# Second attention: exponentials of a sample by groups, a gap of prompt work at its end, and an earlier start of its loads

### Which function is being tuned?

```python
def fox_attention(q, k, v, Fq, Fk, q_pos, k_pos):
    # per block of queries; F is the cumulative sum of the log forget gates
    s = jnp.einsum('bqhd,bkhd->bhqk', qb, k).astype(jnp.float32) * (Dh ** -0.5)
    s = s + Fqb[..., :, None] - FkT[:, :, None, :]
    s = jnp.where((k_pos[None, :] <= qpb[:, None])[None, None], s, -jnp.inf)
    p = jax.nn.softmax(s, axis=-1).astype(v.dtype)
    return jnp.einsum('bhqk,bkhd->bqhd', p, v)

past_k = cache_k[page_table].reshape(DB, past_len, H_FOX, DH)
past_v = cache_v[page_table].reshape(DB, past_len, H_FOX, DH)
```

### What was edited?

The exponentials of a sample become units of their own, `be`, one for each group of pages. The first one stands behind `bn` with a weight of 8, so that the merged list puts prompt units between it and the first `bt`; the others stand behind the `bt` of the group before, with no weight. The turn of a prompt tile's output, `u`, moves from behind its weighting to behind the first `t` of the next tile. The `t` of the two sample-memory tiles get the weight 3000. The page numbers are loaded and clamped in `queries` and kept in a tile that `attend_b` reads. The first small loads and the gates of the first two groups are issued by ScalarE; SyncE begins with the pages, and clears the old semaphores at its end.

```diff
 def prompt_units():
     ...
-            units += [(("t", n, s, r), 110 * min(4, blocks - 4 * r)) for s, r in groups_of(n)]
+            turns = [(("t", n, s, r), 3000 if mem_s(n) else 110 * min(4, blocks - 4 * r)) for s, r in groups_of(n)]
+            units += turns[:1]
+            if n > 0 and not mem_s(n - 1):
+                units.append((("u", n - 1), 120))
+            units += turns[1:]
     ...
             units.append((("v", n), 220 * blocks))
-            if not mem_s(n):
-                units.append((("u", n), 120))
 def page_units():
-        units = [(("bs", 0, x), 4) for x in range(NG)] + [(("bn", 0), 0.5)]
+        units = [(("bs", 0, x), 4) for x in range(NG)] + [(("bn", 0), 0.5), (("be", 0, 0), 8)]
         for b in range(DB):
             for x in range(NG):
                 units.append((("bt", b, x), 0.5))
+                if x + 1 < NG:
+                    units.append((("be", b, x + 1), 0))
     ...
             if b + 1 < DB:
-                units.append((("bn", b + 1), 0.5))
+                units += [(("bn", b + 1), 0.5), (("be", b + 1, 0), 8)]
     ...
         def _(sp):
-            g.clear_old(sp)
-            sp.dma_start(ids[:], pages).then_inc(ids_in, 16)
-            sp.dma_start(k_new, kv_new[:, 0:NF]).then_inc(knew_in, 16)
-            sp.dma_start(krow[:], kv_rows[0, 0]).then_inc(krow_in, 16)
     ...
-            sp.wait_ge(ids_done, 1)
             for x in range(KS // GP):
                 load_k(0, x)
             sp.wait_ge(none_set, 2)
-            for x in range(0, 2 * FS, 2):
+            for x in range(2, 2 * FS, 2):
                 load_f(0, x)
     ...
+            g.clear_old(sp)
             sp.wait_ge(bo_done, DB)
     ...
             def turn_pages(u):
-                piece = [x < x1 for _, x1 in PIECES].index(True)
-                pe.wait_ge(bexp_done, len(PIECES) * b + piece + 1)
+                pe.wait_ge(bexp_done, NG * b + x + 1)
     ...
         def _(act):
+            act.dma_start(k_new, kv_new[:, 0:NF]).then_inc(knew_in, 16)
+            act.dma_start(krow[:], kv_rows[0, 0]).then_inc(krow_in, 16)
     ...
+            act.wait_ge(none_set, 1)
+            for n in range(PARTS):
+                act.dma_start(fg[32 * n:32 * n + H_FOX, 0], fg_in_dram[n, :, 0, 0:2 * W]).then_inc(f_in[0], 16)
     ...
-            def page_probs(b):
+            def page_probs(u):
+                _, b, x = u
                 act.wait_ge(bmax_done, b + 1)
                 need(act, sm_done, b)
-                for i, (x0, x1) in enumerate(PIECES):
-                    cols = sc[:, x0 * W:x1 * W if x1 < NG else KEYS + DS]
-                    nc.scalar.activation(cols, cols, ACT.Exp, bias=nm[:], accum_out=bsums[:, i:i + 1]).then_inc(
-                        bexp_done, 1)
+                cols = sc[:, x * W:x * W + W if x + 1 < NG else KEYS + DS]
+                nc.scalar.activation(cols, cols, ACT.Exp, bias=nm[:], accum_out=bsums[:, x:x + 1]).then_inc(bexp_done, 1)
     ...
-            dve.wait_ge(ids_in, 16)
-            V.tensor_scalar(ids[:], ids[:], 0, cache_k.shape[0] - 1, ALU.max, ALU.min).then_inc(ids_done, 1)
     ...
-                elif u[0] == "bt" and u[2] == NG // 2:
+                elif u[0] == "bt" and u[2] == NG - 1:
                     page_sums(u[1])
```

More of the change, by code:

```diff
@@ L1890, in ffn_down, with queries @@
     g.close()
-def queries(g, a, w, gain, w_f, b_f, pages, cache_f, t_in, q_t, logf_out, fgt, fg_out):
+def queries(g, a, w, gain, w_f, b_f, pages, page_ids, n_pages, cache_f, t_in, q_t, logf_out, fgt, fg_out):
     nc = g.nc
@@ L1953, in queries @@
      pages_in, f_done, hot_done, pp_done, pt_in, pt_done, off_in, off_done, lpt_in, lpt_done, fg_in, fg_done,
-     part_done, rest_of_part) = (
+     part_done, rest_of_part, page_ids_in, page_ids_done) = (
         g.sem(n) for n in (
@@ L1958, in queries @@
             "pages_in f_done hot_done pp_done pt_in pt_done off_in off_done lpt_in lpt_done fg_in fg_done "
-            "part_done rest_of_part").split())
+            "part_done rest_of_part page_ids_in page_ids_done").split())
     logf_stored = g.pool_sem("logf_stored")
@@ L1979, in _ @@
             sp.dma_start(ids[:], pages.broadcast_to([P, R])).then_inc(ids_in, 16)
+            sp.dma_start(page_ids[:], pages).then_inc(page_ids_in, 16)
             for dst, src in ((phys, t_in["phys"]), (later_pages, t_in["later_pages"]), (batch_sel, t_in["batch_sel"])):
@@ L1994, in _ @@
                 sp.wait_ge(fg_stored[s], 16 * 2 * PARTS * (H_FOX // HG // 2))
+            sp.wait_ge(page_ids_done, 1)
         @block.gpsimd
@@ L2207, in page_numbers @@
                 V.tensor_copy(idf[:], ids[:]).then_inc(f_done, 1)
+                dve.wait_ge(page_ids_in, 16)
+                V.tensor_scalar(page_ids[:], page_ids[:], 0, n_pages - 1, ALU.max, ALU.min).then_inc(page_ids_done, 1)
                 dve.wait_ge(f_done, 1)
@@ L2263, in queries, with attend_b @@
     g.close()
-def attend_b(g, q_t, kv, fgt, logf, pages, cache_k, cache_v, fg_in_dram, mem_k, mem_v, cache_mem_kt, cache_mem_v,
+def attend_b(g, q_t, kv, fgt, logf, ids, cache_k, cache_v, fg_in_dram, mem_k, mem_v, cache_mem_kt, cache_mem_v,
              t_in, cat):
@@ L2282, in attend_b @@
     VW = NF // G
-    PIECES = ((0, 1), (1, 3), (3, 5), (5, NG))
     MB = 4
@@ L2347, in attend_b @@
     qm = g.sb("qm", [P, 2, DB, H_MEM, DS])
-    ids = g.sb("ids", [1, DB * PAGES], I32)
     kr, vr = g.sb("kr", [P, KS, HP, PAGE]), g.sb("vr", [P, VS, NF])
@@ L2359, in attend_b @@
     gm, nm = g.sb("gm", [HT, NG + 1]), g.sb("nm", [HT, 1])
-    bsums, sm, rs = g.sb("bsums", [HT, len(PIECES)]), g.sb("sm", [HT, 1]), g.sb("rs", [HT, 1])
+    bsums, sm, rs = g.sb("bsums", [HT, NG]), g.sb("sm", [HT, 1]), g.sb("rs", [HT, 1])
     pt = g.sb("pt", [P, 2, GP + 1, HT])
@@ L2403, in attend_b @@
     vrow_in = [g.sem(f"vrow_in{s}") for s in range(2)]
-    (none_set, spread_set, ids_in, ids_done, tables_in, knew_in, krow_in, mk_s_in, mv_s_in, zeroed, f_turned, f_ready, k_turned, kn_ready, lfw_done,
+    (none_set, spread_set, tables_in, knew_in, krow_in, mk_s_in, mv_s_in, zeroed, f_turned, f_ready, k_turned, kn_ready, lfw_done,
      fn_in, fn_done, qc_ready, scores_in, biased, masked, max_done, exp_done, o_in, ot_ready, o_turned, rsum_done,
@@ L2407, in attend_b @@
      last_stored) = (g.sem(n) for n in (
-         "none_set spread_set ids_in ids_done tables_in knew_in krow_in mk_s_in mv_s_in zeroed f_turned f_ready k_turned kn_ready lfw_done "
+         "none_set spread_set tables_in knew_in krow_in mk_s_in mv_s_in zeroed f_turned f_ready k_turned kn_ready lfw_done "
          "fn_in fn_done qc_ready scores_in biased masked max_done exp_done o_in ot_ready o_turned rsum_done "
@@ L2439, in _ @@
         def _(sp):
-            g.clear_old(sp)
-            sp.dma_start(ids[:], pages).then_inc(ids_in, 16)
-            sp.dma_start(k_new, kv_new[:, 0:NF]).then_inc(knew_in, 16)
-            sp.dma_start(krow[:], kv_rows[0, 0]).then_inc(krow_in, 16)
-            for dst, src in ((lfn, logf[SEQ:SEQ + NS]), (later_new, t_in["later_new"]),
-                             (new_mask[0:H_FOX * DS], t_in["new_mask"]), (new_mask[H_FOX * DS:], t_in["new_mask"][0:HW])):
-                sp.dma_start(dst[:], src).then_inc(tables_in, 16)
             def load_f(b, x):
@@ L2456, in page_at @@
                     ids[0:1, b * PAGES + j:b * PAGES + j + 1], engines=[sp.engine], min_val=0,
-                    max_val=cache.shape[0] - 1, skip_runtime_bounds_check_because="DVE has clamped the page numbers"))
+                    max_val=cache.shape[0] - 1, skip_runtime_bounds_check_because="the stage before has clamped the page numbers"))
             def load_k(b, x):
@@ L2777, in _ @@
         def _(act):
+            act.dma_start(k_new, kv_new[:, 0:NF]).then_inc(knew_in, 16)
+            act.dma_start(krow[:], kv_rows[0, 0]).then_inc(krow_in, 16)
+            for dst, src in ((lfn, logf[SEQ:SEQ + NS]), (later_new, t_in["later_new"]),
+                             (new_mask[0:H_FOX * DS], t_in["new_mask"]), (new_mask[H_FOX * DS:], t_in["new_mask"][0:HW])):
+                act.dma_start(dst[:], src).then_inc(tables_in, 16)
+            act.wait_ge(none_set, 1)
+            for n in range(PARTS):
+                act.dma_start(fg[32 * n:32 * n + H_FOX, 0], fg_in_dram[n, :, 0, 0:2 * W]).then_inc(f_in[0], 16)
             act.wait_ge(k_turned, 1)
@@ L2853, in _ @@
                     probs_t(u)
-                elif u[0] == "bn":
-                    page_probs(u[1])
+                elif u[0] == "be":
+                    page_probs(u)
                 elif u[0] == "bt":
@@ L2952, in new_scores @@
                     wait_filled(dve, ("bt", b - 1, NG - 1))
-                need(dve, bexp_done, len(PIECES) * b)
+                need(dve, bexp_done, NG * b)
                 V.tensor_tensor_reduce(sc[:, KEYS:], g.ps[0:HT, bank_of(u), 0:DS], fn[:, b], 1.0, NEG, ALU.add, ALU.max,
@@ L2961, in page_sums @@
             def page_sums(b):
```

(8 more changed lines are left out.)

### What does the profiler show before the change?

The page is one execution under the profiler, slowest core; times in us unless marked ns, Lnnn a source line. Parts: engine busy times, 40 slices in busy tenths (PEclk is TensorE's granted clock), DMA queues, the critical chain, the costliest instruction groups (busy, mean ns, idle before and its releaser), DMA issues. The chain is left out here.

```text
span 3492.1 us, 52023 instructions
## 1 busy us (share of the span) xinstructions
PE 3121.0 (89%) x19505; PEld 2594.1 (74%) x19505; DVE 1315.0 (38%) x2470; ACT 986.0 (28%) x2077; POOL 337.8 (10%) x719
## 2 busy tenths in 40 slices
PE   6997869899999699989878888887598999996999
PEld 5886658899999588777773444444388999995887
DVE  3202655455555302220323444443154555554022
ACT  4312443223222202121223333333232222222020
POOL 0000210011111100000000111112200111111000
PEclk9998779999999899989989999999799999998999
DMA  5213443232232557641239998899632323325575
GB/s 196 94 74 106 153 165 115 97 103 84 94 102 65 208 205 284 239 165 49 80 91 328 335 342 301 300 336 357 255 115 98 103 79 100 102 65 196 215 273 203
DMA packets 206648, 599.99 MB, mean 172 GB/s; under 512 B 40753, under 2 KB 71858, under 8 KB 188290
## 3 DMA queue, kind: packets, MB, share of 16 engines
q1 hardware_dynamic: 170706, 490.58, 39.3%
q0 software_dynamic: 29280, 83.40, 7.5%
q10 hardware_dynamic: 6480, 23.60, 1.7%
HBM read 487.88 MB, written 109.59 MB: 171 GB/s over the span
## 5 line engine op out<-in xcount | busy, mean ns | idle before, releaser
L1637 PE MATMUL ps<-a_lo,ffn_up_w_hi 128*128 128x364 f32 (+1 forms) x2112 | 467.8, 330 | 8.5 <-DVE ffn_up_w_lo L1594 8.5
L1637 PE MATMUL ps<-a_hi,ffn_up_w_hi 128*128 128x364 f32 (+1 forms) x2112 | 467.3, 330 | 0.0
L1637 PE MATMUL ps<-a_hi,ffn_up_w_lo 128*128 128x364 f32 (+1 forms) x2112 | 467.0, 330 | 0.0
L1637 PEld LDWEIGHTS ps<-a_lo,ffn_up_w_hi 128*128 128x128 f32 x2112 | 367.8, 189 | 9.3 <-DVE ffn_up_w_lo L1594 9.3
L1637 PEld LDWEIGHTS ps<-a_hi,ffn_up_w_hi 128*128 128x128 f32 x2112 | 367.9, 189 | 0.0
L1637 PEld LDWEIGHTS ps<-a_hi,ffn_up_w_lo 128*128 128x128 f32 x2112 | 367.5, 188 | 0.0
L1883 PE MATMUL ps<-ffn_down_w_hi,ffn_down_y_lo 128*128 128x512 f32 x792 | 313.2, 395 | 60.4 <-DMA ffn_down_y_lo<-y_lo 55.1
L1884 PE MATMUL ps<-ffn_down_w_hi,ffn_down_y_hi 128*128 128x512 f32 x792 | 311.3, 393 | 0.0
L1885 PE MATMUL ps<-ffn_down_w_lo,ffn_down_y_hi 128*128 128x512 f32 x792 | 311.0, 393 | 0.0
L1574 ACT ACTIVATE ffn_up_up<-ps 128x364 f32<-128x364 f32 (+1 forms) x264 | 101.2, 457 | 587.2 <-PE ps L1637 587.2
L540 PE MATMUL ps<-project_w_hi,a_lo 128*128 128x512 f32 x608 | 240.6, 396 | 21.7 <-DVE project_w_lo L509 19.8
(11 more groups left out here) (320 smaller groups left out, 4536.4 us busy)
## 6 DMA issues: line engine op xcount, KB each, us to landing
attend_b_kr<-in_cache_kt SPq DMA_DIRECT2D x256, 384.0 KB, 5.0
attend_b_vr<-in_cache_v SPq DMA_DIRECT2D x256, 384.0 KB, 5.6
ffn_down_y_hi<-y_hi SPq DMA_DIRECT2D x34, 1408.0 KB, 6.2
ffn_down_y_lo<-y_lo SPq DMA_DIRECT2D x34, 1408.0 KB, 10.7
w_raw<-in_w_up SPq DMA_DIRECT2D x44, 1024.0 KB, 7.7
y_hi<-ffn_up_y_hi POOLq DMA_DIRECT2D x44, 576.0 KB, 4.3
y_lo<-ffn_up_y_lo POOLq DMA_DIRECT2D x44, 576.0 KB, 8.4
w_raw<-in_w_down SPq DMA_DIRECT2D x44, 512.0 KB, 8.1
```

The costliest lines, as they stand in the source:

```text
L1637: last = nc.tensor.matmul(g.ps[:, 3 * x + j, 0:cn], w, m[:, k, c0:c0 + cn], start=(k == 0 and n == 0), stop=(k == KD - 1 and n == 2))
```

### How fast was the old version?

| | before |
|---|---|
| median of 3 runs | 3500.03 us (3495.79 to 3501.22) |
| the profiled execution, own time | 3493.79 us |
| its span | 3492.1 us |
| TensorE busy (share of the span) | 3121.0 us (89%) |
| VectorE busy | 1315.0 us (38%) |
| ScalarE busy | 986.0 us (28%) |
| mean granted TensorE clock | 0.947 |
| DMA moved | 599.99 MB, mean 172 GB/s |

### What did the forecast say?

The prediction took the second attention as bounded by TensorE, with DMA close behind. Its savings in TensorE's waits summed to 45 us, less 7 us for transfers, leaving 38 us and a forecast of 3462 us, range 3438 to 3490.

### Did it help?

Run time went down by 1.1%.

| | before | after |
|---|---|---|
| median of 4 runs | 3500.62 us (3495.79 to 3506.80) | 3457.28 us (3453.98 to 3461.61) |
| ratio | | 0.9885, interval 0.9869 to 0.9902 |
| span of the profiled execution | 3492.1 us | 3455.4 us |
| TensorE busy | 3121.0 us (89%) | 3123.7 us (90%) |
| ScalarE busy | 986.0 us | 996.5 us |

The kernel became 1.15% faster: 40 us by the ratio (34 to 46), 43 us by the medians; the spans differ by 36.7 us.

What follows compares the result with a forecast made beforehand.

Steps and rivals of the forecast that it cites:

- The gap hides the first exponentials: Second attention, ends of samples: TensorE waits 16.1 us for the eight samples' first exponentials; prompt work hides 13 us.
- Late copies of page probabilities: Second attention: TensorE waits 10.3 and 5.8 us for page probabilities copied late; one exponential per group saves half, 8 us.
- The turn of the output: Prompt tiles: the output's turn waits 18.8 us for the copy ahead; a turn of probabilities between takes off 15 us.
- The page numbers ready and the gates in a queue of their own: Start of the second attention: TensorE waits 15.1 us for gates queued behind twelve pages; removing this is worth 9 us.
- Seven us taken off for transfers: Second attention: transfers take part of the gain, since pages aren't consumed in held stretches; 7 us off, leaving 38.
- The strongest way to a slower kernel: Pages pause during prompt work, DMA cannot catch up, TensorE waits 6 us more per sample: 3510 us; slower 0.09.
- Thirty-two more exponentials: ScalarE in the second attention: 32 added exponentials and more accumulator reads cost about 1.9 us per sample, off the path.

### Why was the prediction right on the time, and which of its steps missed?

The forecast was 3462 us, 38 us less, faster with a chance of 0.82; measured were 3457.28 us, 40 us less by the ratio. The time and the direction were right, and so was TensorE as the engine whose waits count, but for the stage's start, where transfers set the pace. That the sum came so near is in part luck: the gap and the late copies, 13 and 8 us in it, brought 21 us together, but 16 of them without any gap; and the 7 us taken off for transfers made up for the turn of the output and the start, 24 us in the sum and 16 measured.

**The main cause** is that ScalarE is no longer held for a whole sample's exponentials. Before, four pieces in a row kept it from all other work for 4.5 us a sample (at one sample from 2125.76 to 2130.30 us, and a copy of page probabilities followed at once), and TensorE waited for its copies of probabilities. With one exponential per group of pages, a sample's sums moved behind the last of them and nothing else changed, the kernel took 16 us less (ratio 0.9954, 0.9938 to 0.9971), although TensorE's wait for a sample's first exponentials was left as it was (16.5 us for 16.1). With the gap of prompt work at a sample's end added, it was 21 us (0.9939, 0.9919 to 0.9960). The turn of a tile's output in its new place brought 10 us alone, the earlier start 6 us; the three make 37 us, and the whole change measures 40 us (34 to 46), so the parts add up within their intervals, and the groups are the largest of them.

1. *The gap hides the first exponentials: 13 us.* Missed. The wait did fall from 16.1 to 1.7 us with the gap alone, but that kernel was no faster (1.0004, 0.9991 to 1.0017): the prompt work put in the gap needed ScalarE, which was busy with the four pieces, three waits of 1.3 us together became 17.7, and in sum TensorE stood still as long as before (133.9 us for 134.1). The step took a row of waits for the price of its removal. With the groups, which leave ScalarE free between them, the wait fell as far (16.5 to 1.7 us), and the gap brought 5 us more, which the intervals do not separate from nothing.
2. *Late copies of page probabilities: 8 us, half of 16.* Right mechanism, too small. The groups without the gap brought 16 us. Their trace shows 9.5 us less of waits for copies (10.3, 5.8 and 5.1 became 6.8, 2.8 and 2.1; the third, for the prompt's copies, was not in the sum) and TensorE busy 6.2 us less at a granted clock of 0.94 for 0.92. The clock was no term of the forecast.
3. *The turn of the output: 15 us of 18.8.* Too high by the median, though the interval just reaches it: the wait is gone, but the move alone brought 9.8 us (3.5 to 15.7). In its trace TensorE stands still 16.7 us less and is busy 8.1 us more at a clock of 0.91 for 0.92; three waits for ScalarE rose from 10.4 to 20.1 us.
4. *The page numbers ready and the gates in a queue of their own: 9 us.* The size was near (6.3 us with the whole earlier start, 0.7 to 11.5), but only the first of the two reasons holds. With the gates left behind the pages, and a wait of 7.8 us for them, the earlier start still brought 7.3 us (2.8 to 12.2): what counts is that the pages begin 6.8 us sooner after the stage's first memset (7.1 and then 0.3 us). Up to the first turn of page probabilities DMA moves about the same, some 22.7 MB by an estimate from its rates, in the kernel before (320 GB/s for 71.1 us) and with the earlier pages, gates early or late (354 GB/s for 63.9 and 64.3 us, at a share of 1.01 and 1.02). With the gates early as well, the first scores came 14.8 us sooner, and the same 272 matmuls then took 48.6 us instead of 41.0: 4.6 us more of busy time at a clock of 0.89 for 0.96, and 3.0 us more of standing still.
5. *Seven us taken off for transfers.* Of the right order: the waits for value pages rose from 2.9 to 7.4 us and for the samples' memory values from 3.4 to 12.1, while that for the memory keys fell from 8.6 to 2.7, 7.3 us more in sum. The strongest way to a slower kernel, 6 us more of waiting per sample, did not occur.
6. *Thirty-two more exponentials, about 1.9 us per sample, off the path.* Right in kind, as the kernel with them became faster, and too high: ScalarE is busy 244.17 us in the stage for 234.13, 1.3 us per sample. The reads of the accumulator, 0.19 us each, overlap the exponentials and add almost nothing.

On step 4 the Trainium skill, page "DMA: Bandwidth & Descriptors", section "Issuing engines are not separate DMA queues", says that transfers issued by several engines end up on the same 16 DMA engines, and that issuing from more of them saves only the time to issue. The measurements agree: the gates issued by ScalarE in place of SyncE left the gain at 6.3 us beside 7.3.

Each kernel has one trace, so the split between waits and clock is that of these traces. In the stages ahead of the second attention, with the same code and 8701 matmul records, TensorE was busy 1638.57 us in the trace before, 1639.69 with groups and gap, 1642.19 with the groups alone, 1648.11 with the turn moved and 1650.72 with the gap alone: a busy time that differs by 6 to 10 us between two traces is within what unchanged work shows there. The weight of 3000 on the samples' memory tiles, the later sums of a sample and the later clearing of semaphores were not tried by themselves.

### What carries over to other kernels?

A row of waits tells where an engine stands, not what its removal brings: before pricing work put into a wait, ask whether the engine that ends the wait is also needed by that work. A long block of work on an engine off the critical path can be worth cutting up where others read small results from it, even at more total work (here 10 us more on ScalarE, 16 us less in all). Where transfers are full from the first page on, as at the start of this stage, the earlier first transfer brought the gain, and an earlier consumer brought nothing more.

### What did the runs show of the hardware that was not expected?

In these traces TensorE's busy time for the same work moves as much as the waits do. With the same 5872 matmul records in the stage, it was 558.14 us before (clock 0.92), 548.36 us with the groups and the gap (0.94) and 566.28 us with the turn of the output moved alone (0.91). All runs together bear the direction out: over the whole kernel the mean granted clock was 0.9474 with the groups and the gap (5 runs) and 0.9428 with the turn moved (10), where the kernel before had 0.9446 on the same chip (26); with the groups alone it was 0.9467 (7), for 0.9439 before (16). The 26 runs of the kernel before themselves go from 0.940 at 3507.63 us to 0.950 at 3484.61. In both sets of its runs a clock higher by 0.001 goes with some 2.2 us less; by that, an estimate, the clock is some 6 of the 16 us of the groups, and takes some 4 us from the moved turn.

In the stretch up to the first turn of page probabilities 272 matmuls took 34.10 us at 0.96 and 38.70 us at 0.89, where page numbers and gates were ready early and TensorE began sooner. There the clock had been at its upper level from 1826 to 1829 us and was at its lower one, 1.2 GHz, from 1830 to 1839, with TensorE busy all the time:

```profile
1830.00:1839.00 9.00, 9.00 (x24) 2.51 (x20) 0.83 (x3) 2.48 (x3) 0.00 (x0) 0.50 1.02 365
```

The Trainium skill, page "TensorE: Matmul & The Clock Gate", section "HAM oscillation — how this bites in real kernels", says that waits which break up the matmuls put the array back to its lower clock, so that work after the wait runs slower. The changed kernel's trace agrees at one place: TensorE stood still from 1842.6 to 1849.9 us, the clock was 1.00 up to 1845 and 0.50 from 1846 to 1855, and the 16 page matmuls behind the wait took 3.65 us where the 16 ahead of it had taken 1.89. The early start does not agree: before its clock fell at 1829 to 1830 us, TensorE had stood still only 0.16 us of the 8 us since 1821.4. Nor does the moved turn of the output show it, since there TensorE stood still less in sum and the clock was lower all the same. What lowers the clock in these two is open.

The end of a busy matmul is modelled in the trace, so these busy times are taken only in comparison of equal work.
